# Decayed q and k of the half levels in shared arrays, in a decoder layer's recurrence

### What does this kernel compute?

```python
forget = lb + (1.0 - lb) * jax.nn.sigmoid(f_logit)
log_f = jnp.log(jnp.maximum(forget, MIN_FORGET))
k = (1.0 - lb) * jax.nn.sigmoid(-f_logit)
...
def chunk_step(state, inp):
    qc, kc, vc, lfc = inp
    cum = jnp.cumsum(lfc, axis=2)
    o_inter = jnp.einsum("bhtd,bhdv->bhtv", qc * jnp.exp(cum), state)
    rel = jnp.where(causal, cum[:, :, :, None, :] - cum[:, :, None, :, :], MASK_VALUE)
    decay = jnp.where(causal, jnp.exp(rel), 0.0)
    scores = jnp.einsum("bhtd,bhsd,bhtsd->bhts", qc, kc, decay)
    o = o_inter + jnp.einsum("bhts,bhsv->bhtv", scores, vc)
    last = cum[:, :, -1:, :]
    state = (jnp.exp(last[:, :, 0, :])[..., None] * state
             + jnp.einsum("bhsd,bhsv->bhdv", kc * jnp.exp(last - cum), vc))
    return state, o
```

### What was edited?

The record keeps seven arrays of 128 columns and two edge columns. Arrays 0 and 1 are q of the chunk and of the diagonal, 2 and 3 k of the same; arrays 4 to 6 each hold one half level, k in the first halves and q in the second halves. The memset of `o` and the waits for it go. The same instructions write q and k, to other columns; the products of a half level read one array as both operands, and the mask picks the same scores.

```diff
-WIDE = 2 * LV * P + 2
+NARR = 4 + NHV
+WIDE = NARR * P + 2
...
+        def arr(i):
+
+            return o[:, :, i * P:(i + 1) * P]
+
         def ql(i):
-            return o[:, :, i * P:(i + 1) * P]
+            return arr({0: 0, LV - 1: 1}.get(i, 3 + i))
 
         def kl(i):
-            return o[:, :, (LV + i) * P:(LV + i + 1) * P]
+            return arr({0: 2, LV - 1: 3}.get(i, 3 + i))
...
-        lb_ok, init = at.sem("lb_ok"), at.sem("init")
+        lb_ok = at.sem("lb_ok")
...
-                pool.memset(o[:], 0.0).then_inc(init, 1)
...
-                            pool.wait_ge(init, 1)
...
-                    dve.wait_ge(init, 1)
...
-                        dve.tensor_copy(o[:, :, 2 * LV * P:], e0[:].rearrange("p h (b t) -> p h b t", t=CH)[:, :, :, CH - 1]).then_inc(a["edge_ok"], 1)
+                        dve.tensor_copy(o[:, :, NARR * P:], e0[:].rearrange("p h (b t) -> p h b t", t=CH)[:, :, :, CH - 1]).then_inc(a["edge_ok"], 1)
...
+        def arr(t, i):
+            return qk[:, t % 3, :, i * P:(i + 1) * P]
+
         def ql(t, i):
-            return qk[:, t % 3, :, i * P:(i + 1) * P]
+            return arr(t, {0: 0, LV - 1: 1}.get(i, 3 + i))
 
         def kl(t, i):
-            return qk[:, t % 3, :, (LV + i) * P:(LV + i + 1) * P]
+            return arr(t, {0: 2, LV - 1: 3}.get(i, 3 + i))
 
         def edge(t, i):
-            return qk[:, t % 3, :, 2 * LV * P + i:2 * LV * P + i + 1]
+            return qk[:, t % 3, :, NARR * P + i:NARR * P + i + 1]
```

### What did one profiled run look like?

How to read it: one execution, slowest core, us unless ns; L and a number is a source line. 1 busy time by engine, 2 the same in 40 slices (tenths; PEclk the granted TensorE clock), 3 DMA queues, 4 the chain that set the end, 5 groups by cost and what they waited for, 6 DMA issues and landing times. The chain is left out here.

```text
span 2852.0 us, 40902 instructions
## 1 busy us (share of the span) xinstructions
PE 2528.8 (89%) x12996; PEld 2119.7 (74%) x12996; DVE 1963.4 (69%) x2756; ACT 1661.0 (58%) x2759; POOL 688.1 (24%) x640
## 2 busy tenths in 40 slices
PE   7999999996674687878879996999999999997998
PEld 5878788774673576757768885888888888886886
DVE  3354555455575888898943447999999999996443
ACT  4537456463122676767832224888888888885442
POOL 1132323235111454454610011000000000002332
PEclk9999999998898899989989997999999999998999
DMA  5556757566995110100044325446464666313442
GB/s 182 199 187 242 258 179 276 201 218 248 344 332 174 49 38 12 38 8 8 12 176 148 141 109 200 147 151 232 155 229 157 237 237 241 129 45 136 138 147 89
DMA packets 187691, 459.59 MB, mean 161 GB/s; under 512 B 14880, under 2 KB 59040, under 8 KB 185504
## 3 DMA queue, kind: packets, MB, share of 16 engines
q1 hardware_dynamic: 155552, 312.03, 31.6%
q0 software_dynamic: 32000, 145.84, 13.6%
HBM read 324.06 MB, written 133.76 MB: 161 GB/s over the span
## 5 line engine op out<-in xcount | busy, mean ns | idle before, releaser
L2166 DVE TENSOR_TENSOR moe_wl<-moe_w,keep_wh 128x1024 fp32r<-128x1024 f32 x564 | 655.6, 1216 | 46.8 <-ACT keep_wh L2092 46.4
L2092 ACT ACTIVATE keep_wh<-moe_w 128x1024 fp32r (+1 forms) x564 | 564.7, 1053 | 62.7 <-PE moe_psU L2248 36.8
L1085 POOL TENSOR_SCALAR att_pr<-att_pr,att_coef 128x512 f32<-128x512 f32 (+3 forms) x160 | 228.7, 1442 | 241.4 <-DVE att_coef L1275 154.7
L604 PE MATMUL in_psM<-in_whi,in_hhi 128*128 128x512 f32 x640 | 254.8, 398 | 28.3 <-ACT in_hhi L370 19.4
L604 PE MATMUL in_psM<-in_whi,in_hlo 128*128 128x512 f32 x640 | 252.9, 395 | 0.0
L604 PE MATMUL in_psM<-in_wlo,in_hhi 128*128 128x512 f32 x640 | 252.8, 395 | 0.0
L1137 ACT ACTIVATE att_pr<-att_psS,att_nm 128x512 f32<-128x512 f32 (+3 forms) x320 | 196.5, 621 | 91.0 <-DVE att_nm L1252 88.9
L482 DVE TENSOR_TENSOR in_wlo<-in_wraw,in_whi 128x2048 fp32r<-128x2048 f32 (+1 forms) x64 | 132.4, 2068 | 146.3 <-ACT in_whi L378 146.3
L1380 PE MATMUL att_psS<-att_khi,att_qs 128*128 128x512 f32 (+3 forms) x320 | 147.3, 461 | 71.0 <-ACT att_pr L1137 67.8
L1252 DVE TENSOR_REDUCE att_nm<-att_psS 128x2 f32<-128x1024 f32 (+3 forms) x160 | 169.9, 1063 | 40.4 <-PE att_psS L1383 23.6
L1403 PE MATMUL att_psO<-att_v,att_wT 128*128 128x128 f32 (+1 forms) x1088 | 156.7, 288 | 15.2 <-ACT att_wT L1146 15.1
(11 more groups left out here) (328 smaller groups left out, 6268.7 us busy)
## 6 DMA issues: line engine op xcount, KB each, us to landing
in_wraw<-w_in SPq DMA_DIRECT2D x48, 1024.0 KB, 6.7
decayed<-in_o POOLq DMA_DIRECT2D x16, 2564.0 KB, 10.1
rec_qk<-decayed SPq DMA_DIRECT2D x16, 2564.0 KB, 10.3
moe_w<-w_gate SPq DMA_DIRECT2D x16, 2048.0 KB, 10.5
moe_w<-w_up SPq DMA_DIRECT2D x16, 2048.0 KB, 15.3
moe_w<-w_down SPq DMA_DIRECT2D x16, 2048.0 KB, 21.1
y_rows<-moe_y POOLq DMA_DIRECT2D x47, 512.0 KB, 4.2
tok<-in_st POOLq DMA_DIRECT2D x80, 256.0 KB, 3.7
```

Of the source, the lines that this page charges most:

```text
L604: last = pe.matmul(out_, l, r, start=(k == 0 and i == 0), stop=(k == KD - 1 and i == 2))
L1085: pool.tensor_scalar(pr1[:, i % 3, cut], pr1[:, i % 3, cut], coef[:, i % 2, 1, j:j + 1], None, ALU.mult).then_inc(scaled, 1)
L2092: act.activation(wh[:, ring(t, n)], raw(n, slot), ACT.Copy).then_inc(wh_ok, 1)
L2166: dve.tensor_tensor(wl[:, ring(t, n)], raw(n, slot), wh[:, ring(t, n)].bitcast(F32), ALU.subtract).then_inc(wl_ok, 1)
```

### What were the times without the change?

| what | value |
|---|---|
| measured time, median of 3 | 2853.64 us |
| profiled execution's own time | 2853.66 us |
| its span in the profile | 2852.0 us |
| busy: PE, DVE, ACT, POOL | 2528.8, 1963.4, 1661.0, 688.1 us |
| store of a unit to `decayed` | 16 times, 2564 KB, 10.1 us to landing |
| load of a tile's record | 16 times, 2564 KB, 10.3 us to landing |
| products k by q of the levels | from 726.2 to 891.7 us of the span |
| memset of `o` | once, 4.37 us, at 0.85 us |

### What was predicted before the run?

TensorE was to pace most of the projection, a tile's chain of copies and products the recurrence, so only transfers at their seam counted: 4.5 + 2.4 + 3 + 1 = 10.9 us off 2853.6, predicted 2843 us, range 2836 to 2849.

### What happened to the run time?

Change in run time: -0.53%.

The changed kernel takes 2838.13 us (median of 7 runs, 2833.12 to 2844.88) against 2853.64 us before. The ratio is 0.9947, 95% interval [0.9933, 0.9961], which is 15.1 us of 2853.6 (11.1 to 19.1). The forecast was 2843 us, in a range of 2836 to 2849.

The account below looks back on a forecast made before the run.

Parts of the forecast that it names:

- No gain per tile: Inside projection and recurrence, most time doesn't hang on record size; DMA is busy but nobody waits for it; nothing gained.
- Two waits for a store: Projection's last two units each wait for the previous unit's store, 9.8 us; about 2.5 us off each, 4.5 together.
- the exponentials of the last unit: At the projection's tail, they end at 698.94 us and can move little, so two store waits give 4.5, not 5 us.
- The last store: Goes out at 705.26 us, before the next stage opens at 714.26; shorter records were to save 2.4 us.
- The first load: First product of the recurrence waits for the first record and constants behind it; about 3 of 12.0 us saved.
- The early wait for v: In the recurrence, TensorE waits once for v, 2.7 us; perhaps 1 us of it saved.
- The sum: Over both stages: 4.5 + 2.4 + 3 + 1 = 10.9 us saved, from 2853.6 to 2842.7 us.
- The memset gives nothing: The memset left out ran in the first 5 us beside idle engines, so dropping it saves nothing.
- Transfers that cost by row and not by byte: Rival for store and load: shorter rows take as long, time about 2852 us; chance of within 0.2% was 0.13.

### Why was the prediction right, and where its terms were off?

The main cause of the 15.1 us (11.1 to 19.1) is that transfers in line where projection and recurrence meet move 1796 KB in place of 2564 KB. With all transfers at 1282 columns again and the memset back, and the shared arrays kept, the kernel took 2853.98 us (0.9999 of before). With the last eight of 16 stores and the first three of 16 loads narrow, and the other 21 transfers wide, it took 2838.64 us (0.9947, the ratio of the change itself, uncertain by 0.0017). Narrow stores alone gave 7.4 us (3.7 to 11.1), narrow loads alone 6.3 us (3.1 to 9.7).

**No gain per tile: held.** The forecast said that inside the stages nobody waits for the record or for DMA. That is too wide: GpSimd waited 132.6 us for the load of `g` from 740 to 880 us before the change. That wait fell to 105.0 us in the same length of the stage after the change, and the chain kept its pace all the same. DMA was busy 0.88 of 740 to 880 us before and 0.66 after, TensorE 110.9 and 110.5 us in it. From tile 2 to the last product it took 142.1 us before and after. In five of the six experiments, with loads wide or narrow, it took 142.1 to 142.2 us, and 142.9 in the sixth, with wide loads and narrow stores. Up to the store of unit 11, 636 us into the span, nothing was gained either (636.1 before, 636.4 after).

**Two waits for a store, 4.5 us: 5.2 us measured, and there are three.** The forecast counted the last two units' waits for the store of the unit before. The first write of unit 12 waits for the store of unit 11 as well, and the forecast left that wait out. The kernel before, and behind it the kernel after:

```profile
636.08 0.54 POOL L329 DMA_DIRECT2D decayed<-in_o  x1
...
649.28 0.69 DVE L530 TENSOR_TENSOR in_o<-in_q,in_e 128x512 f32<-128x512 f32 x1 [6.11 <-DMA decayed<-in_o]
```

```profile
636.44 0.54 POOL L332 DMA_DIRECT2D decayed<-in_o  x1
...
648.06 0.69 DVE L532 TENSOR_TENSOR in_o<-in_q,in_e 128x512 f32<-128x512 f32 x1 [4.52 <-DMA decayed<-in_o]
```

It shrank from 13.2 to 11.6 us behind the store's issue; as that store itself went out 0.4 us later, unit 12 and the store of unit 13 came 1.2 us sooner. From 600 to 690 us TensorE waited 5.3 us for VectorE before and 2.7 after. With only the last four stores narrow this one was still wide and took 12.8 us; with the last eight narrow it took 11.4 us, and the first product came 1.0 us sooner. The two waits that were counted gave 31.33 - 27.35 = 4.0 us between the stores of units 13 and 15. Each store became 2.1 to 2.3 us shorter for its waiter (9.85 to 7.76 and 9.82 to 7.52 us) where 2.5 was assumed, and the work between these waits took 0.4 us more. That the exponentials of the last unit would hold the tail was wrong: they ended at 698.94 before and 694.73 after. The products that they read are made only when the unit before has finished its half levels, so they came forward with it.

**The last store, 2.4 us: 1.8 measured** (9.00 to 7.16 us from issue to the opening of the next stage). **The first load, 3 us: 2.1 measured** (11.98 to 9.87 us from the opening to the first product). Both were taken a little too near to the ratio of the bytes, 0.70; the measured ratios are 0.80 and 0.82. The experiments repeat both: 9.0 us with a wide last store and 7.2 with a narrow one, 11.9 to 12.0 us with wide first loads and 10.0 to 10.2 with narrow ones.

**The early wait for v, 1 us: the mis-sized term, 3.5 us measured.** The forecast took 1 us off TensorE's 2.7 us wait for the v of the second tile. That load is issued behind two more record loads, 7.7 us after the opening before and 5.6 us after it with shorter records. TensorE's products that read it, before and then after:

```profile
741.03 1.13 PE L870 MATMUL rec_psU<-rec_v,rec_kDT 128*128 128x128 f32 x8 [2.69 <-DMA rec_v<-tok]
```

```profile
728.63 1.11 PE L875 MATMUL rec_psU<-rec_v,rec_kDT 128*128 128x128 f32 x8
```

Shorter records take away the whole wait, and the stretch from the first to the third tile fell from 23.4 to 19.9 us. With all loads wide it was 25.0 and 26.3 us in two kernels, with narrow first loads 19.9 to 20.7 in four. Of these four only the one with all stores and loads narrow had no wait for v left; the others kept 0.6 to 1.0 us. Behind it nothing gives the gain back.

**The sum: 10.9 us forecast, 12.7 us in the traces up to the last product** (891.7 to 879.0). The rest of the profiled difference, 4.0 us, lies behind it. From the last product to the first of the output projection it took 574.0 us before and 570.5 after; single executions of the experiments gave 564.9 to 570.0, with 568.8 where all transfers were wide. So the 574.0 stands at the high end of a scatter that doesn't go with the record; no run shows that the change acts there, and the cause of this part stays open. So some luck is in the 2843 us forecast. The wait left out and the v term gave 3.7 us more than counted, the other terms 2.0 us less, and the 2.4 us between the 12.7 us in the traces and the 15.1 us in the times have no cause that a run shows.

**The memset gives nothing: held.** With it back and all transfers narrow the kernel took 2835.88 us (0.9944 [0.9926, 0.9962]). The store of unit 11 went out at 636.4 us without the memset, at 636.1 with it before the change, and at 635.8 to 638.0 in the six experiments. **Transfers that cost by row and not by byte**, the rival named for no gain, fell: with the same number of rows each transfer in line took 1.8 to 2.3 us less. The Trainium skill, DMA: Bandwidth & Descriptors, section Anatomy of one DMA, puts a transfer at a fixed part of about 2 us and a part that goes with the bytes. By that an estimate for the store of 9.85 us is 2.0 + 7.85 x 0.70 = 7.5 us; the trace agrees, with 7.76 and 7.52 us. The same section of the Trainium skill has a rate for the bytes, 436 GB/s, by which an estimate is 8.0 us for 2564 KB and 6.2 us for 1796 KB; both are too low here, and the measured times decide.

### What carries over to other kernels?

A transfer that looks hidden by its share of the stage can be in line at the two ends of the stage: follow the last store, the barrier, the first load and what is queued behind it, and count every wait of the tail, those early ones too that push TensorE back. Fewer bytes there pay almost what they would pay if cut everywhere: here 11 narrow transfers of 32 gave 2838.64 us (0.9947) and all 32 gave 2835.88 us (0.9944), and the intervals of these ratios overlap. Where a small load is issued behind big ones, take its wait as a term of its own. It hangs on the bytes of all that stand ahead: here a wait of 2.7 us vanished whole.

### What did the hardware show besides?

A VectorE instruction of the projection can take several times its usual time while GpSimd works on SBUF. The one that makes `eBq`, 0.68 or 0.69 us in 15 of 16 units, took 4.12 us from 636.86 us in the kernel before, beside GpSimd's products from 637.26 us. In all eight kernels one unit had such a row, at the same place. The kernel with all transfers wide had a second one, 3.93 us, at unit 13, where the next weight split started at 672.29 us, and TensorE waited 8.7 us for splits in place of 4.5. The tail of this single execution fell back by 4.3 us between the stores of units 12 and 13. This may be one source of the spread of 2846 to 2862 us among runs of the kernel before; no run shows how much of it. The Trainium skill, SBUF — State Buffer, section SBUF: two separate sides, describes a pair of ports that VectorE, where it reads two inputs from SBUF, and a GpSimd instruction that reads SBUF hold in turns, each for a whole instruction, and the one that starts first goes first. The trace agrees in that VectorE took 3.4 us longer beside GpSimd. It does not agree in the order: in these rows of the kernel before, VectorE's instruction starts 0.40 us before GpSimd's three and ends 0.56 us behind the last of them. When the ports were taken no row shows. The rows:

```profile
636.86 4.12 DVE L524 TENSOR_TENSOR in_eBq<-in_cum 128x512 f32<-128x512 f32 x1
...
637.26 3.16 POOL L317 TENSOR_TENSOR in_eH<-in_cum 128x512 f32<-128x512 f32 x3
```
